# Attention projection of q, k and gate by seven block products in place of eight

## The diff under test

For the first 768 tokens of units 1 to 23 the product is cut into blocks: input channels in two halves (k = 0, 1, four blocks of 128 each), output channels in two blocks (b = 0, 1), tokens in two chunks (0, 1). The eight block products become seven products of sums of blocks. The four sums of token blocks are made once by GpSimd, the four sums of weight blocks in every unit by VectorE, and the halves of all of them are split off; the seven results are added up by VectorE with ScalarE's copies from PSUM. The last 384 tokens and unit 0 are computed as before. There is one buffer for the weights' halves in place of two, split by blocks of output channels. VectorE multiplies by sine and cosine from a copy of the product in SBUF, one unit later, and GpSimd makes the rotary adds alone, in place. One quarter of the tokens' halves is stored and loaded back before the values. The loops over units are unrolled. The value units are computed as before.

```diff
 TensorE
-                        for d in range(DT):
-                            for j, (a, x) in enumerate(operands(p, b, d)):
-                                for c in range(NCH):
-                                    mm = product(p, b, d, j, c, a, x)
+            def product(bank, left, right, first, stop):
+                for i, ((w_hi, w_lo), (x_hi, x_lo)) in enumerate(zip(left, right)):
+                    for j, (a, x) in enumerate(passes(w_hi, w_lo, x_hi, x_lo)):
+                        mm = pe.matmul(ps[:, bank, 0:CH], a, x, start=(first and i == 0 and j == 0),
+                                       stop=(stop and i == len(left) - 1 and j == 2), skip_group_check=True)
+                return mm
...
+            def unit(n):
+                pe.wait_ge(w_lo_done, w_ready(n, 0))
+                pe.wait_ge(evicted, moved(n - 1, "near_near"))
+                product(Z1, weights(0, 0), quarter(0, 0), True, True).then_inc(proj_done, 1)
+                pe.wait_ge(s_lo_done, s_ready(n, 0))
+                if n == 1:
+                    pe.wait_ge(t_lo_done, 1)
+                else:
+                    pe.wait_ge(combined, summed(n - 1, "second"))
+                product(Z2, sums_of(1), mixed(1), True, True).then_inc(proj_done, 1)
+                pe.wait_ge(snapped, 2 * (n - 1) + 1)
+                product(Z1, weights(0, 1), quarter(1, 0), False, True).then_inc(proj_done, 1)
+                pe.wait_ge(s_lo_done, s_ready(n, 1))
...
+                product(Z4, sums_of(2), mixed(2), True, True).then_inc(proj_done, 1)
...
+                product(Z3, sums_of(0), mixed(0), True, True).then_inc(proj_done, 1)
+                pe.wait_ge(w_lo_done, w_ready(n, 1))
...
+                product(Z4, weights(1, 1), mixed(3), False, True).then_inc(proj_done, 1)
+                pe.wait_ge(snapped, 2 * (n - 1) + 2)
+                product(Z3, sums_of(3), quarter(1, 1), False, True).then_inc(proj_done, 1)
+                for b in range(2):
+                    pe.wait_ge(evicted, moved(n - 1, f"late{b}"))
+                    product(LATE[b], weights(b, 0) + weights(b, 1), quarter(0, 2) + quarter(1, 2), True, True).then_inc(proj_done, 1)
 ScalarE
+            for n in range(1, UNITS):
+                func = ACT.Silu if n >= ROPE else ACT.Identity
+                act.wait_ge(proj_done, made(n - 1, "late1"))
+                tiles.split_hi(act, n, 1)
...
+                act.copy(near(n)[:, chunk(0)], ps[:, Z1, 0:CH]).then_inc(snapped, 1)
...
+                act.activation(near(n)[:, chunk(0)], ps[:, Z1, 0:CH], func).then_inc(evicted, 1)
+                act.wait_ge(proj_done, made(n, "fifth"))
+                act.copy(far(n)[:, chunk(1)], ps[:, Z3, 0:CH]).then_inc(snapped, 1)
+                if n <= ROPE:
+                    turned_hi(n - 1, 0)
+                    if n + 1 < UNITS:
+                        sums_hi(n + 1, 0)
+                    turned_hi(n - 1, 1)
...
+                act.wait_ge(proj_done, made(n, "late0"))
+                tiles.split_hi(act, n + 1, 0)
+                if n + 1 < UNITS:
+                    sums_hi(n + 1, 1)
 VectorE
+            def sine(n):
...
+                dve.scalar_tensor_tensor(turned[:], made_x[n % 2][:], SCALE if n < H else 1.0,
+                                         cs[:, 1:2, :].to_broadcast([P, 2, T]), ALU.mult, ALU.mult).then_inc(sined, 1)
...
+            for n in range(1, UNITS):
+                tiles.split_lo(dve, n, 1, w_ready(n, 1))
+                if n <= ROPE:
+                    sine(n - 1)
+                dve.wait_ge(snapped, 2 * (n - 1) + 1)
+                add(n, "second", near(n)[:, chunk(1)], Z2, near(n)[:, chunk(0)], "sixth")
+                if n <= ROPE:
+                    cosine(n - 1)
+                else:
+                    scale(n - 1)
+                dve.wait_ge(combined, summed(n, "second"))
+                add(n, "third", far(n)[:, chunk(0)], Z4, near(n)[:, chunk(1)], "seventh")
+                dve.wait_ge(combined, summed(n, "third"))
+                dve.wait_ge(snapped, 2 * (n - 1) + 2)
+                dve.tensor_tensor(far(n)[:, chunk(1)], far(n)[:, chunk(1)], far(n)[:, chunk(0)], ALU.add).then_inc(combined, 1)
+                dve.wait_ge(combined, summed(n, "far_far"))
+                add(n, "far_near", far(n)[:, chunk(0)], Z4, near(n)[:, chunk(1)], "far_near")
+                dve.wait_ge(combined, summed(n, "far_near"))
+                add(n, "near_far", near(n)[:, chunk(1)], Z3, near(n)[:, chunk(1)], "near_far")
+                if n + 1 < UNITS:
+                    sums(n + 1, (2, 0, 1, 3))
+                if n <= ROPE:
+                    turned_lo(n - 1, 0)
+                if n + 1 < UNITS:
+                    sums_lo(n + 1, 0)
+                if n <= ROPE:
+                    turned_lo(n - 1, 1)
...
+                tiles.split_lo(dve, n + 1, 0, w_ready(n + 1, 0))
+                if n + 1 < UNITS:
+                    sums_lo(n + 1, 1)
 GpSimd
-                        pool.tensor_tensor(stage[:, b, :], xs[:, 2 * b, :], xs[:, 3 - 2 * b, :],
-                                           ALU.add if b else ALU.subtract).then_inc(rotated, 1)
+            pool.tensor_tensor(t_sum[0][:], x_of(0, 1), x_of(0, 0), ALU.subtract).then_inc(t_summed, 1)
+            pool.wait_ge(t_summed, 1)
+            pool.tensor_tensor(t_sum[1][:], x_of(1, 1), t_sum[0][:], ALU.subtract).then_inc(t_summed, 1)
+            pool.wait_ge(t_summed, 2)
+            pool.tensor_tensor(t_sum[2][:], x_of(1, 1), x_of(0, 1), ALU.subtract).then_inc(t_summed, 1)
+            pool.tensor_tensor(t_sum[3][:], x_of(1, 0), t_sum[1][:], ALU.subtract).then_inc(t_summed, 1)
+            def rotate(n, b):
+                pool.wait_ge(cosined, n + 1)
+                x = made_x[n % 2][:, b, :]
+                pool.tensor_tensor(x, x, turned[:, 1 - b, :], ALU.add if b else ALU.subtract).then_inc(rotated, 1)
```

More of the change, by code:

```diff
@@ L155, in __init__ @@
         self.w_src = w_src
[L156 to L161, removed]
+        self.x = tile("x", [P, DT, 2 * CH], 49152, F32)
@@ L167, in load_x, with normed, half @@
+        self.w_hi_done, self.w_lo_done = (nc.alloc_semaphore(f"p1_{n}") for n in ("w_hi_done", "w_lo_done"))
+    def normed(self, c, d):
+        return self.x_late[:, d, :] if c == NCH - 1 else self.x[:, d, c * CH:(c + 1) * CH]
+    def half(self, part, c, d):
+        if c == NCH - 1:
+            return (self.late_hi, self.late_lo)[part][:, d, :]
+        return self.quarter[d // 4, c][part][:, d % 4, :]
     def load_x(self, eng, x_src, c):
         tok = slice(c * CH, (c + 1) * CH)
-        eng.dma_start(self.x[:, :, tok], x_src.rearrange("d p t -> p d t")[:, :, tok]).then_inc(self.x_in[c], 16)
+        into = self.x_late[:, :, :] if c == NCH - 1 else self.x[:, :, tok]
+        eng.dma_start(into, x_src.rearrange("d p t -> p d t")[:, :, tok]).then_inc(self.x_in[c], 16)
@@ L625, in _, with project, made, value_made @@
             pool.memset(sh.eps[:, :], EPS).then_inc(ones_set, 1)
-def project(nc, sh, layer, tiles, x_src, x_stored, w_src, kinds, rope, out, past=None, ahead=None, heads=None):
+def project(nc, sh, tiles, x_src, x_stored, rope, out, kept_d, past, ahead, heads):
+    LAYER = 1
+    ROPE, GATE = 2 * H, H
+    UNITS = ROPE + GATE
+    EVENTS = ("first", "sixth", "near_near", "seventh", "fifth", "far_near", "near_far", "late0", "late1")
+    SUMS = ("second", "third", "far_far", "far_near", "near_far")
+    def made(n, event):
+        return 1 + int(event == "late1") if n == 0 else 2 + len(EVENTS) * (n - 1) + EVENTS.index(event) + 1
+    def value_made(j, at):
+        return made(UNITS - 1, "late1") + TT * j + at + 1
+    def moved(n, event):
+        return 4 if n == 0 else 4 + 3 * (n - 1) + ("near_near", "late0", "late1").index(event) + 1
+    def summed(n, event):
+        return len(SUMS) * (n - 1) + SUMS.index(event) + 1
+    def w_ready(n, b):
+        return 2 * n + b + 1
+    def v_ready(j):
+        return 2 * UNITS + 3 + j
+    def s_ready(n, pair):
+        return 2 * (n - 1) + pair + 1
@@ new lines, in project @@
+        own_nmax, own_lsum, own_linv = (own_small[:, 2 * k:2 * k + 2] for k in range(3))
+        own_ratio, own_osum, own_olog, own_orstd, own_ofac = (own_small[:, k:k + 1] for k in range(6, 11))
+        ps = ctx.enter_context(nc.psum_tensor("p1_ps", [P, 8, BANK], F32))
+        Z1, Z2, Z3, Z4, LATE = 0, 1, 2, 4, (5, 6)
+        WHOLE = ((Z1, Z2, LATE[0]), (Z3, Z4, LATE[1]))
+        SCORE, TURN = 3, 7
+        ORDER = [TT - 1] + list(range(TT - 1))
+        VA = 5
+        V_STORES = (5, 2)
@@ L685, in project @@
+        s_summed, s_hi_done, s_lo_done = (sem(n) for n in ("s_summed", "s_hi_done", "s_lo_done"))
         proj_done = sem("proj_done")
-        drained = [sem(f"drained{s}") for s in range(2)]
[L687 to L739, removed]
-                    ahead_of(k)
-                    body(k, k["iters"] - 1, False)
-                elif k["last"]:
-                    with eng.Fori(0, k["iters"] - 1) as i:
```

(262 more changed lines are left out.)

497 lines of the change are left out of this document (239 added, 258 removed).

## The program it belongs to

```python
def attn_project(h, w_in):
    b, n, _ = h.shape
    q, k, v, g = jnp.split(h @ w_in, 4, axis=-1)      # w_in: 1024 x 8192, each part 2048 wide
    return (q.reshape(b, n, N_HEADS, 2, HEAD_DIM),
            k.reshape(b, n, N_HEADS, 2, HEAD_DIM),
            v.reshape(b, n, N_HEADS, V_DIM),
            g)
...
            qs, ks_, vs, gs = attn_project(hs, w_in_attn[j])
            qs = apply_rope(qs, cos, sin)             # x * cos + rot(x) * sin, latent tokens
            ks_ = apply_rope(ks_, cos, sin)
```

## Baseline

| | |
|---|---|
| time, median of 3 runs | 2233.52 us (2232.45 to 2233.87) |
| span of the profiled execution | 2232.1 us |
| mean granted TensorE clock | 0.989 |
| TensorE busy | 2169.6 us, 97% |
| VectorE busy | 1159.2 us, 52% |
| ScalarE busy | 799.1 us, 36% |
| GpSimd busy | 86.5 us, 4% |
| the 3456 matmuls of q, k and gate (L866) | first start 675.5 us, last start 1278.9 us |

### Profiler output for the unedited kernel

The page is one execution under the profiler, slowest core; times in us unless marked ns, Lnnn a source line. Parts: engine busy times, 40 slices in busy tenths (PEclk is TensorE's granted clock), DMA queues, the critical chain, the costliest instruction groups (busy, mean ns, idle before and its releaser), DMA issues. The chain is left out here.

```text
span 2232.1 us, 33378 instructions
## 1 busy us (share of the span) xinstructions
PE 2169.6 (97%) x13623; PEld 2080.6 (93%) x13623; DVE 1159.2 (52%) x1776; ACT 799.1 (36%) x1454; POOL 86.5 (4%) x40
## 2 busy tenths in 40 slices
PE   8999999989999999999999999999999999999997
PEld 3999877989998999999999999999999999989997
DVE  4777464664245445544411132228888888875223
ACT  3511132233122112111321233336666666665110
POOL 0000000000000122112100000000000000000000
PEclk9999999989999999999999999999999999999999
DMA  8355343685234444765622544443444433308332
GB/s 332 137 175 174 124 146 104 250 306 161 75 130 135 141 122 131 204 155 130 167 90 80 216 162 165 157 164 134 161 161 161 159 141 114 121 1 264 114 128 85
DMA packets 124222, 339.22 MB, mean 152 GB/s; under 512 B 14272, under 2 KB 69696, under 8 KB 113856
## 3 DMA queue, kind: packets, MB, share of 16 engines
q1 hardware_dynamic: 124096, 337.46, 45.1%
HBM read 224.12 MB, written 113.25 MB: 151 GB/s over the span
## 5 line engine op out<-in xcount | busy, mean ns | idle before, releaser
L1776 PE MATMUL o_ps<-o_y_hi,o_w 128*128 128x384 f32 x1536 | 395.7, 337 | 14.8 <-DVE o_y_lo L1884 13.3
L1776 PEld LDWEIGHTS o_ps<-o_y_hi,o_w 128*128 128x128 f32 x1536 | 280.9, 190 | 16.3 <-DVE o_y_lo L1884 13.7
L866 PE MATMUL p_ps<-p_h_hi,p_w_hi 128*128 128x384 f32 x1152 | 267.5, 335 | 2.3 <-DVE p_xs L1091 2.3
L866 PE MATMUL p_ps<-p_h_hi,p_w_lo 128*128 128x384 f32 x1152 | 267.3, 335 | 0.0
L866 PE MATMUL p_ps<-p_h_lo,p_w_hi 128*128 128x384 f32 x1152 | 267.1, 335 | 0.0
L1776 PE MATMUL o_ps<-o_y_lo,o_w 128*128 128x384 f32 x768 | 258.7, 337 | 0.0
L866 PEld LDWEIGHTS p_ps<-p_h_hi,p_w_hi 128*128 128x128 f32 x1152 | 206.1, 188 | 2.6 <-issue 2.6
L866 PEld LDWEIGHTS p_ps<-p_h_lo,p_w_hi 128*128 128x128 f32 x1152 | 206.2, 188 | 0.0
L866 PEld LDWEIGHTS p_ps<-p_h_hi,p_w_lo 128*128 128x128 f32 x1152 | 206.1, 188 | 0.0
L2175 ACT ACTIVATE a_e<-a_ps,a_nmax 128x1152 f32<-128x1152 f32 x127 | 155.4, 1224 | 62.6 <-DVE a_nmax L2236 62.6
L2132 PE MATMUL a_ps<-a_v_hi,a_at_hi 128*128 128x256 f32 x576 | 173.0, 300 | 0.0
(11 more groups left out here) (263 smaller groups left out, 4055.4 us busy)
## 6 DMA issues: line engine op xcount, KB each, us to landing
p_w_raw<-w_in_dram SPq DMA_DIRECT2D x32, 1024.0 KB, 7.0
o_y_raw<-y_dram SPq DMA_DIRECT2D x96, 192.0 KB, 3.6
g_wada<-w_ada_dram SPq DMA_DIRECT2D x16, 1024.0 KB, 6.8
f_w_raw<-w_u_dram SPq DMA_DIRECT2D x32, 512.0 KB, 4.2
o_w_raw<-w_out_dram SPq DMA_DIRECT2D x32, 512.0 KB, 4.1
g_dram<-g_stage SPq DMA_DIRECT2D x16, 576.0 KB, 3.2
f_g<-g_dram SPq DMA_DIRECT2D x8, 1152.0 KB, 7.6
y_dram<-f_y SPq DMA_DIRECT2D x8, 1152.0 KB, 5.3
```

Source lines behind the costliest of these rows:

```text
L866: return pe.matmul(ps[:, 4 * b + c, 0:CH], a, x[:, c * CH:(c + 1) * CH], start=(d == 0 and j == 0), stop=(d == DT - 1 and j == 2))
L1776: mm = pe.matmul(ps[:, d, 0:CH], a, m, start=(e == 0 and j == 0), stop=(e == ET - 1 and j == 2))
```

## On the chip

The kernel needs nearly the same time, 0.33% more.

The kernel after takes 2241.47 us, median of 5 runs (2238.06 to 2243.07), against 2233.52 us before: a ratio of 1.0033, 95% interval 1.0021 to 1.0046. It is slower by about 8 us, where 29 us less were forecast. The profiled execution of after spans 2236.2 us, 4.1 us more than that of before; it is the shortest of the five (2238.06 us), so the sum of its pieces comes to about half of the 8 us.

The account below looks back on a forecast made before the run. The prediction took TensorE to bound the projection and summed 2233.5 - 47.8 (fewer matmuls) + 5 (unit ends) + 10 (start) + 4 (passage to the value units) = 2204.7 us; it forecast 2205 us, between 2190 and 2222.

Parts of the forecast that it names:

- the tight place is the end of a unit: After the seventh product, 8.3 us of VectorE work against TensorE's 8.3 us of late tokens; 0.3 us waiting in 16 units.
- Its count of VectorE's operations: In a rotary unit, VectorE's added operations and halves were put at 17.5 us of the unit's 22.8 us.
- The saving itself: In units 1 to 23, 132 matmuls each in place of 144, 0.173 us apiece: 47.8 us less, all on the path.
- GpSimd beside VectorE: In rotary units, GpSimd's 5.3 us of adds nearly stop VectorE, but should fall where it waits for products anyway.
- The way to a slower kernel that the prediction named: Half of GpSimd's 5.3 us holds back every rotary unit's weights: 42 us more, about 2247 us; slower overall had chance 0.08.
- The start: Once, GpSimd's four token sums, 3.6 us each, and the low halves behind them delay unit 1 by about 10 us.
- The passage to the value units: Once, going from the projection's last units to the value units was said to cost 4 us.
- the handover from unit to unit: TensorE's waiting at the end of a unit for the next unit's first weights: 0.3 us in 16 units, 5 us.

## Looking back

### Why the prediction was wrong

- **The main cause of the slower kernel is a wait that the sum left out.** VectorE's sine product writes into the buffer that still holds the low halves of the rotary result before, and waits until their stores to memory have landed: 46.8 us in the 15 units in which it has this to do, by which it delays the adds behind it; TensorE, which needs the second of them, waits 18.2 us there. With the low-half stores read from another buffer (the low halves in memory are left out), at the same place in the queue and of the same size, the kernel took 2215.8 us in place of 2241.5, a ratio to before of 0.992; with nothing changed but ScalarE's order, so that the stores go out sooner, 2217.6 us. Either way one of these units falls from 24.79 to 23.22 us, which is 15 x 1.57 = 23.6 us. About 1.6 us of that is TensorE's clock: behind the longest of its waits, 2.3 us, 11 matmuls started 0.32 us apart in place of 0.173, at a granted clock of 0.51. Without the wait the change makes the kernel faster, with it slower.
- **The step that failed** is the claim that the tight place is the end of a unit, with 0.3 us of waiting there in each of 16 units, 5 us in all. That place costs what was said: with the wait for the stores gone, a unit with rotary work takes 23.2 us, against 22.8 for 132 matmuls at 0.173 us, and 0.33 us of the difference lies at the next unit's first product. The loss is in the middle of the unit, where the prediction took VectorE to have time to spare: 24.79 us less 22.8 are about 2 us a unit in place of 0.3. Its count of VectorE's operations was right (17.5 us a unit forecast, 19.45 measured, 2.1 of them the stall beside GpSimd told below), but it left out what each of them waits for. The kernel has the buffer and the semaphore in plain sight, two names at one address.
- **The saving itself was right.** 276 matmuls went, at 0.173 us each 47.8 us. The last seven units of the gate, which have no sine product and none of its wait, show it nearly undisturbed: 23.0 us each (1109.84 to 1271.06 us) in place of 25.0 (574.2 us for 23 units before).
- **GpSimd beside VectorE: right about the stall, and right that it costs nothing in this place.** VectorE's one add with both operands in SBUF that falls beside GpSimd's adds took 2.63 us, and 0.56 without them. With GpSimd's adds cut to one column the kernel took 2241.0 us, no less; and with the wait for the stores gone TensorE waits for none of VectorE's adds. The way to a slower kernel that the prediction named, half of GpSimd's time in the tail of a unit, is not what happened; that its 2247 us lies near the measured 2241.5 is chance.
- **The start: about 10 us forecast, 10.4 measured.** From the projection's first matmul to unit 1's first it is 39.8 us (672.35 to 712.19) against 29.4 before (675.50 to 704.94). VectorE stood nearly still while GpSimd made the token sums; unit 0 then took 4.0 us longer (31.0 in place of 27.0), and TensorE waited 8.65 us for VectorE ahead of unit 1 in place of 2.28. No run took the sums away, so how much of the 10.4 us is the standstill and how much VectorE's added halves stays open. Behind that pause the next 18 matmuls started 0.32 us apart in place of 0.173, about half the rate, at a granted clock of 0.50, the lower of its two levels, 1.2 GHz: 18 x 0.147 = 2.6 us that the sum did not have. The Trainium skill, "Trainium Architecture — The Big Picture", section "What this means for kernel authors", says that TensorE runs at 1.2 or 2.4 GHz depending on recent activity; the trace agrees, 0.32 us at a granted clock of 0.50 behind the idle 8.65 us, and 0.173 us once it is 1.00.
- **The passage to the value units: 4 us forecast, about 12 measured.** TensorE starts them 1.6 us late for the last weights, and needs 10.5 us longer for them: it waits 8.4 us for banks that ScalarE and VectorE have not drained, since ScalarE waits for the last gate unit's two stores, 10.5 us from issue to landing in the median (the later one 11.3), and the 17 matmuls behind this pause come 0.21 us apart in place of 0.12, which is another 1.6 us. The loads of the next stage, 4.3 MB ahead of that store in the queue, are only part of it: with them moved behind the store it landed in 8.4 us and the kernel took 2237.9 us. What holds the rest was not tried.

The sum again, piece by piece, from the two profiled executions (us):

| piece | before | after | difference | forecast |
|---|---|---|---|---|
| start to the projection's first matmul | 675.50 | 672.35 | -3.15 | 0 |
| from there to unit 1's first | 29.44 | 39.84 | +10.40 | +10 |
| units 1 to 23 | 574.18 | 560.47 | -13.71 | -42.8 |
| value units, to the attention's first matmul | 221.19 | 231.74 | +10.55 | +4 |
| the rest | 731.79 | 731.80 | 0 | 0 |
| span | 2232.1 | 2236.2 | +4.1 | -28.8 |

The first piece has its 3.15 us in work that the change hardly touches: 2.4 of them are there by 472 us, and the five profiles that have the new projection spread from 672.1 to 674.5 us. They are no gain of the change.

Of the 29.1 us that units 1 to 23 fell short, 23.6 are the wait for the stores with the slow stretch behind it, 2.6 the clock behind the first pause, and 1.6 the late start of the value units, which the forecast had under the passage. That leaves 1.3 us for the handover from unit to unit beyond the 5 us forecast.

### What to carry to other kernels

When a change shares one buffer between two uses, put the wait for the older use into the sum: if that is a store, the time from the last write through its place in the queue to its landing, not its size alone, and look at which operations the waiting engine holds back, since an engine that works through a fixed order passes its wait on to everything behind. An engine's total of busy time (VectorE 292 us of the 372 of these 15 units) says nothing of such a wait. And look at orders before buffers: one line moved on ScalarE, which had nothing to do with the wait by its name, gave back 24 us.

### What the runs showed of the hardware that was not expected

GpSimd's additions brought VectorE's operations on two tiles of SBUF to a near standstill. Timeline of before, VectorE, and of after, VectorE and GpSimd, at the start of the projection:

```profile
682.38 1.41 DVE L1036 SCALAR_TENSOR_TENSOR p_x<-p_x,mod,ss 128x256 f32<-128x256 f32 x4 [6.22 <-ACT ss L106]
...
679.21 9.78 DVE L1195 SCALAR_TENSOR_TENSOR p_x_late<-p_x_late,mod,ss 128x256 f32<-128x256 f32 x4 [6.16 <-ACT ss L106]
...
681.36 3.56 POOL L1390 TENSOR_TENSOR p_t_sum<-p_x 128x1536 f32<-128x1536 f32 x1
684.88 3.56 POOL L1391 TENSOR_TENSOR p_t_sum<-p_x,p_t_sum 128x1536 f32<-128x1536 f32 x1
```

Four operations of the same form took 1.41 us alone and 9.78 us beside GpSimd. The first three ended 0.1 to 0.3 us behind the end of a sum of GpSimd's each (681.28, 684.92 and 688.43), the fourth at 689.0: while a sum ran, VectorE finished nothing. GpSimd itself kept its pace: 3.48 us for the sum that ran alone, 3.51 to 3.56 for the three beside VectorE. VectorE's adds with one operand in PSUM were not held up: the one at 775.75 us took 0.56 us, in the midst of GpSimd's adds (772.66 to 778.25), as without them. The page of the Trainium skill named above says, in the same section, that VectorE and GpSimd share a pair of SBUF ports under an exclusive lock, not a split of bandwidth; the standstill agrees with it.

A store's issue on SyncE's queue is not of one length. The same 288 KB of low halves took a median of 0.98 us to issue (q) right behind at least two other stores and 0.53 us behind one at most, and their landing 4.3 and 3.4 us.

That TensorE paused does not by itself tell whether the clock falls: 2.29 us of waiting at 796.7 us of after were followed by a granted clock of 0.51, while the pause of 2.28 us ahead of unit 1 in before was followed by matmuls 0.173 us apart.
